# Scatter of expert results by plain f32 matmuls on one copy, a reordered front, and a last matrix taken by columns

**Profiler page.** One profiled execution on the slowest core, in us unless ns is written; L12 is line 12 of the kernel. 1 busy time (PEld: TensorE's weight loads), 2 busy tenths in 40 slices (PEclk: granted clock), 3 DMA queues, 4 the chain that ended last, 5 costly groups with the idle time before them and its releaser, 6 DMA issues.

```text
span 1180.7 us, 13100 instructions
## 1 busy us (share of the span) xinstructions
PE 1139.1 (96%) x5369; PEld 509.3 (43%) x5369; DVE 404.8 (34%) x618; ACT 242.4 (21%) x416; POOL 32.8 (3%) x44
## 2 busy tenths in 40 slices
PE   8999999999999999999999999999999999999996
PEld 7887788863333333333333333333333333333332
DVE  6766654742222333222222222222222222222223
ACT  6756466360000110001000000000000000000000
POOL 1001230200000000000000000000000000000000
PEclk9999999999999999999999999999999999999998
DMA  9553336898999999999999999999999999999994
GB/s 379 214 214 143 143 143 227 353 381 360 425 435 427 430 435 430 427 430 435 429 432 434 431 430 431 436 427 431 435 430 432 432 433 427 432 435 429 432 429 166
DMA packets 21230, 449.27 MB, mean 381 GB/s; under 512 B 2736, under 2 KB 2864, under 8 KB 4944
## 3 DMA queue, kind: packets, MB, share of 16 engines
q1 hardware_dynamic: 21056, 448.82, 90.0%
q10 hardware_dynamic: 144, 0.02, 0.0%
HBM read 447.78 MB, written 1.05 MB: 380 GB/s over the span
## 4 chain that ended last, share of the span: by engine, by line
PE 68%; DMA 28%; ACT 2%; DVE 2%; issue 1%; DVEq 0%; SPq 0%
PE psum L1038 24%; DMA ring_b<-in_w_gate_up 17%; PE psum L862 15%; PE psum L1054 14%; DMA ring_a<-in_w_gate_up 7%; PE psum L1009 4%; DMA ring_b<-in_w_down_p 3%; PE psum L1026 3%; PE psum L1075 2%; PE psum L1015 1%; PE psum L1046 1%; ACT stage_r L561 1%; PE psum L1020 1%; PE psum L840 1%; DVE stage_r L1315 1%
## 5 line engine op out<-in xcount | busy, mean ns | idle before, releaser
L1038 PE MATMUL psum<-ring_b,buffers 128*64 128x512 f32 x1632 | 365.3, 601 | 19.3 <-DMA ring_b<-in_w_gate_up 18.4
L1038 PEld LDWEIGHTS psum<-ring_b,buffers 128*64 128x64 f32 x1632 | 116.2, 138 | 251.9 <-issue 224.6
L1054 PE MATMUL psum<-ring_b,buffers 128*64 128x512 f32 x832 | 186.2, 600 | 2.1 <-DMA ring_b<-in_w_down_p 2.1
L1536 DVE SCALAR_TENSOR_TENSOR x_sb<-psum,wgt,x_sb 128x1024 f32<-128x1024 f32 x63 | 80.1, 1271 | 235.5 <-PE psum L1075 235.5
L862 PE MATMUL psum<-stage_r,model_r 128*128 128x512 f32 x576 | 139.9, 399 | 3.4 <-ACT gate_ca L621 2.0
L779 ACT ACTIVATE buffers<-buffers 128x512 f32<-128x512 f32 x32 | 20.2, 631 | 542.4 <-DVE buffers L1528 542.4
L862 PEld LDWEIGHTS psum<-stage_r,model_r 128*128 128x128 f32 x576 | 107.9, 190 | 28.1 <-issue 3.1
L1054 PEld LDWEIGHTS psum<-ring_b,buffers 128*64 128x64 f32 x832 | 58.3, 138 | 111.4 <-issue 111.4
L1315 DVE TENSOR_TENSOR stage_r<-ring_a,stage_r 128x1024 fp32r<-128x1024 f32 x72 | 90.4, 1274 | 46.0 <-ACT stage_r L561 46.0
L1545 DVE TENSOR_TENSOR y_parts<-psum,y_parts 128x512 fp32r<-128x512 f32 x32 | 22.1, 692 | 216.2 <-ACT y_parts L561 216.2
L1038 PE MATMUL psum<-ring_a,buffers 128*64 128x512 f32 x416 | 91.8, 594 | 3.5 <-DMA ring_a<-in_w_gate_up 3.5
(11 more groups left out here) (175 smaller groups left out, 634.9 us busy)
## 6 DMA issues: line engine op xcount, KB each, us to landing
ring_b<-in_w_gate_up SPq DMA_DIRECT2D x44, 4096.0 KB, 39.3
ring_b<-in_w_down_p SPq DMA_DIRECT2D x24, 4096.0 KB, 38.9
ring_a<-in_w_gate_up SPq DMA_DIRECT2D x12, 4096.0 KB, 38.8
ring_b<-in_w_gate_up SPq DMA_DIRECT2D x14, 2048.0 KB, 10.1
ring_a<-in_w_in_p SPq DMA_DIRECT2D x11, 2048.0 KB, 7.7
ring_a<-in_w_down_p SPq DMA_DIRECT2D x5, 4096.0 KB, 39.4
ring_a<-in_w_br_p SPq DMA_DIRECT2D x3, 2048.0 KB, 7.8
ring_b<-in_w_down_p SPq DMA_DIRECT2D x3, 2048.0 KB, 18.0
```

The lines of the kernel that those rows point to most:

```text
L1038: last = mm(bank[SLOTS * side:SLOTS * (side + 1), :], xg[:, x_chunk(kc):x_chunk(kc) + SLOTS], w[:, c, col + 512 * side:col + 512 * (side + ...
L1054: last = mm(ps_y[SLOTS * half:SLOTS * (half + 1), :], hT_sb[:, P * c + SLOTS * k:P * c + SLOTS * (k + 1)], w[:, c, 512 * half:512 * (half ...
L1536: v.scalar_tensor_tensor(x3[:, t, :], src, wgt[:, bass.ds(e + E * t, 1)], x3[:, t, :], ALU.mult, ALU.add).then_inc(summed, 1)
```

**Old kernel.**

| | before |
|---|---|
| time, median of 3 | 1180.89 us (1180.8 to 1183.97) |
| time of the profiled execution | 1182.38 us |
| its span | 1180.7 us |
| TensorE matmul busy | 1139.1 us (96%) |
| VectorE busy | 404.8 us (34%) |
| ScalarE busy | 242.4 us (21%) |
| read from memory | 447.78 MB, 380 GB/s over the span |
| TensorE waiting for weight loads of experts | 18.4 + 3.5 + 2.1 us |
| chain that ended last | PE 68%, DMA 28%, ACT 2%, DVE 2% |

**Task.**

```python
h = rms_norm(x, g_mix); proj = h @ w_in                      # (256,1024) @ (1024,6144)
...
x = x + merged @ w_out
x = x + moe_ffn(rms_norm(x, g_ffn), w_router, b_router, w_gate_up, b_gate_up, w_down, b_down)

def moe_ffn(...):                                            # D = F = 1024, E = 32, TOP_K = 4
    top_logit, top_e = top_k(xt @ w_router + b_router, 4); top_w = softmax(top_logit)
    for each expert e, over the tokens that chose it:
        h1 = xb @ w_gate_up[e] + b_gate_up[e]                # w_gate_up[e] is 1024 x 2048
        y  = swiglu_clamped(h1) @ w_down[e] + b_down[e]      # w_down[e] is 1024 x 1024
        out[token] += y * top_w[token, e]
```

**Patch.** The scatter reads one f32 copy of the result (`y_sb`) and takes two f32 matmuls for a token tile instead of four in f32r; VectorE's remainder is gone. Two of the ten half buffers (8 and 2) are filled between the front's loads. The first input and weight loads are cut finer, the first step is split in two. In the heads one gate group and two reciprocals change places, GpSimd scales one quarter of the normalised tokens, two of the four bias products move behind the token transposes, and the down bias moves from expert 0 to expert 1. The last two experts' loads are waited for in halves and parts, and the last down matrix is stored by column halves, so that each half is multiplied, copied, scattered, added and stored by itself.

```diff
@@ -83,7 +83,7 @@
     PAIRS = RING // 2
     assert TURN * PER_EXPERT % PAIRS == 0 and (E - 2) % TURN == 0
 
-    HALF_ORDER = [2, 3, 0, 4, 5, 1, 9, 8, 6, 7]
+    HALF_ORDER = [3, 0, 4, 5, 1, 9, 7, 6]
     ORDER = [1, 2, 0, 4, 3]
 
     with ExitStack() as ctx:
...
+        up_tail, down_tail = ([sem(f"{n}_tail{half}") for half in range(m)] for n, m in (("up", 2), ("down", 3)))
+        last_y = sem("last_y")
+        DOWN_TAIL = [(0, 0, 4), (1, 0, 2), (1, 2, 4)]
+        LAST_CHUNK = PER_EXPERT * E - 1
         ring_free = sem("ring_free")
         pool_const, masks_done, dve_const = sem("pool_const"), sem("masks_done"), sem("dve_const")
...
             x_tiles = x[0].rearrange("(t p) d -> p t d", p=P)
             first = cube(slot(0), KC)
-            sp.dma_start(x_raw[:, 0:4, :], x_t[:, 0:4, :]).then_inc(xt_in[0], 16)
-            sp.dma_start(first[:, 0:2, :], front[0][0][:, 0:2, :]).then_inc(first_in, 16)
-            sp.dma_start(first[:, 2:4, :], front[0][0][:, 2:4, :]).then_inc(second_in, 16)
-            sp.dma_start(x_raw[:, 4:8, :], x_t[:, 4:8, :]).then_inc(xt_in[1], 16)
-            sp.dma_start(first[:, 4:8, :], front[0][0][:, 4:8, :]).then_inc(ring_full[0], 16)
+            w_first = front[0][0]
+            sp.dma_start(x_raw[:, 0:2, :], x_t[:, 0:2, :]).then_inc(xt_in[0], 16)
+            sp.dma_start(first[:, 0:2, :], w_first[:, 0:2, :]).then_inc(step_in[0], 16)
+            sp.dma_start(x_raw[:, 2:4, :], x_t[:, 2:4, :]).then_inc(xt_in[1], 16)
+            sp.dma_start(first[:, 2:4, :], w_first[:, 2:4, :]).then_inc(step_in[1], 16)
+            sp.dma_start(x_raw[:, 4:8, :], x_t[:, 4:8, :]).then_inc(xt_in[2], 16)
+            sp.dma_start(first[:, 4:6, :], w_first[:, 4:6, :]).then_inc(step_in[2], 16)
+            sp.dma_start(first[:, 6:8, :], w_first[:, 6:8, :]).then_inc(ring_full[0], 16)
+
+            def buffer_left(b):
+                if b < FRONT_RING or b == RING - 1:
+                    sp.wait_ge(lo_done, steps_through_chunk(max(n for n in range(NFRONT) if front_buffer(n) == b)))
+                elif b == 2:
+                    sp.wait_ge(step_done, S_BR)
+                elif b == 3:
+                    sp.wait_ge(step_done, steps_through(BR_GROUP + 3))
+                elif b == 4:
+                    sp.wait_ge(step_done, steps_through(BR_GROUP + 5))
+                    sp.wait_ge(pool_added, 2)
+                elif b == 5:
+                    sp.wait_ge(tb_done, TB_MERGED + 4)
+                elif b == 6:
+                    sp.wait_ge(x_sum, 1)
+                    sp.wait_ge(logits_done, 1)
+                elif b == 7:
+                    sp.wait_ge(step_done, STEPS)
+                else:
+                    sp.wait_ge(s_done, ALL_HEADS)
+
+            def fill_half(b):
+                buffer_left(b)
+                a = slice(CHUNK * (b % 2), CHUNK * (b % 2 + 1))
+                sp.dma_start(pair(b // 2)[:, a], src_early(ORDER.index(b // 2))[:, a]).then_inc(pair_full[b // 2], 16)
 
             for n in (*range(1, EARLY), NFRONT - 1, *range(EARLY, NFRONT - 1)):
                 src, c = front[n]
+                if n == NFRONT - 1:
+                    fill_half(8)
+                if n == NFRONT - 2:
+                    fill_half(2)
                 if n == NFRONT - 1:
                     sp.wait_ge(pv_done, ALL_HEADS)
                 elif n >= FRONT_RING:
...
@@ -478,12 +504,20 @@
             with sp.Fori(1, TURNS) as turn:
                 for r in range(1, TURN + 1):
                     loads_of(turn, r)
-            loads_of(TURNS, 1)
-            last_chunk = PER_EXPERT * E - 1
-            sp.wait_ge(ring_free, 2 * (last_chunk - PAIRS + 1))
-            for n, (half, c0, c1) in enumerate(LAST_PARTS):
+            sp.wait_ge(ring_free, 2 * (chunk_at(E - 1, 0) - PAIRS + 1))
+            sp.dma_start(pair(chunk_buffer(chunk_at(1, 0))), up_src(E - 1, 0)).then_inc(pair_full[chunk_buffer(chunk_at(1, 0))], 16)
+            for half in range(2):
+                a = slice(CHUNK * half, CHUNK * (half + 1))
+                sp.wait_ge(ring_free, 2 * (chunk_at(E - 1, 1) - PAIRS) + half + 1)
+                sp.dma_start(pair(chunk_buffer(chunk_at(1, 1)))[:, a], up_src(E - 1, 1)[:, a]).then_inc(up_tail[half], 16)
+            for n, (half, c0, c1) in enumerate(DOWN_TAIL):
                 a = slice(CHUNK * half + D * c0, CHUNK * half + D * c1)
-                sp.dma_start(pair(chunk_buffer(last_chunk))[:, a], down_src(E - 1)[:, a]).then_inc(down_full[n], 16)
+                sp.wait_ge(ring_free, 2 * (chunk_at(E - 1, 2) - PAIRS) + half + 1)
+                sp.dma_start(pair(chunk_buffer(chunk_at(1, 2)))[:, a], down_src(E - 2)[:, a]).then_inc(down_tail[n], 16)
+            for n, (q, c0, c1) in enumerate(LAST_PARTS):
+                a = slice(CHUNK * q + 512 * c0, CHUNK * q + 512 * c1)
+                sp.wait_ge(ring_free, 2 * (LAST_CHUNK - PAIRS) + q + 1)
+                sp.dma_start(pair(chunk_buffer(LAST_CHUNK))[:, a], w_down_l[:, a]).then_inc(last_full[n], 16)
 
 
...
-            for n, (t, a) in enumerate(((0, slice(0, D)), (1, slice(0, 512)), (1, slice(512, D)))):
-                sp.wait_ge(summed, NT * E + n + 1)
-                sp.dma_start(out[0][t * P:(t + 1) * P, a], x3[:, t, a]).then_inc(out_done, 16)
-            sp.wait_ge(out_done, 16 * 3)
+            for q in range(2):
+                for t in range(NT):
+                    sp.wait_ge(summed, NT * E + NT * q + t + 1)
+                    sp.dma_start(col_part(out[0][t * P:(t + 1) * P, :], q),
+                                 col_part(x3[:, t, :], q)).then_inc(out_done, 16)
+            sp.wait_ge(out_done, 16 * 2 * NT)
 
 
...
+            pool.wait_ge(x_rstd, 1)
+            nc.gpsimd.tensor_scalar(by_chunks(h2[:, 1, 512:1024]), by_rows(x3[:, 1, 512:1024]),
+                                    rstd[:, SS_X2SUM + 1:SS_X2SUM + 2], None, ALU.mult).then_inc(h2_last, 1)
 
 
...
                 for i in range(split[0], min(upto, STEPS)):
                     n, j = chunk_part(i)
-                    if i < 2:
-                        act.wait_ge((first_in, second_in)[i], 16)
-                    elif j == (2 if n == 0 else 0):
+                    if i < 3:
+                        act.wait_ge(step_in[i], 16)
+                    elif j == (3 if n == 0 else 0):
                         act.wait_ge(ring_full[front_buffer(n)], fills(n))
                     if i >= STAGES:
                         act.wait_ge(step_done, i - STAGES + 1)
-                    copy(stages[i % STAGES][0], step_weights(i)).then_inc(hi_done, 1)
+                    if i == 0:
+                        copy(stages[0][0][:, 0, :], step_weights(0)[:, 0, :]).then_inc(first_hi, 1)
+                        copy(stages[0][0][:, 1, :], step_weights(0)[:, 1, :]).then_inc(hi_done, 1)
+                    else:
+                        copy(stages[i % STAGES][0], step_weights(i)).then_inc(hi_done, 1)
                     split[0] = i + 1
 
...
@@ -627,8 +671,8 @@
 
             act.wait_ge(cols_in, 16)
             for m in range(KC // 2):
-                if m % 2 == 0:
-                    act.wait_ge(xt_in[m // 2], 16)
+                if m < 3:
+                    act.wait_ge(xt_in[m], 16)
                 raw_chunk(hT, x_raw, G_MIX, m)
                 high_parts(m + 1)
             for c, n in ((G_Q, DH), (G_QM, MDH)):
...
+                if s == 3:
+                    gate_out(0)
                 for h in head_at(s):
                     exps(h)
                 for h in head_at(s - TO_OUTPUT):
                     if not is_moba(h) or h % 2 == 1:
                         head_out(h)
                 high_parts(S_GATE + s + 1 + STAGES)
-                if s % 4 == 3:
+                if s % 4 == 3 and s > 3:
                     gate_out(s // 4)
                 if s == YA_STEP:
...
             act.wait_ge(x_rstd, 1)
             for t in range(NT):
-                for half in range(2):
+                for half in range(2 - t):
                     a = slice(512 * half, 512 * (half + 1))
                     copy(by_chunks(h2[:, t, a]), by_rows(x3[:, t, a]),
                          scale=rstd[:, SS_X2SUM + t:SS_X2SUM + t + 1]).then_inc(h2_done, 1)
...
-                if isinstance(e, int) and e == E - 1:
-                    act.wait_ge(ring_free, 2 * PER_EXPERT * E)
-                else:
-                    act.wait_ge(ring_free, e * (2 * PER_EXPERT) + 2 * (chunk_at(1, UP_CHUNKS) + 1))
-                copy(y_hi, ps_y).then_inc(y_out, 1)
+                if isinstance(e, int) and e == 0:
+                    act.wait_ge(scattered, NT)
+                act.wait_ge(ring_free, e * (2 * PER_EXPERT) + 2 * (chunk_at(1, UP_CHUNKS) + 1))
+                copy(y_sb, ps_y).then_inc(y_out, 1)
 
             def sigmoid(e):
...
             y_copy(E - 3)
             sigmoid(E - 1)
+            act.wait_ge(hT_done, E)
+            copy(hT_last, ps_hT).then_inc(hT_out, 1)
             y_copy(E - 2)
-            hidden_out(E - 1)
```

(173 more changed lines are left out.)

56 lines of the change are left out of this document (19 added, 37 removed).

**Estimate beforehand.** The weight stream was taken to pace the experts at 29.1 us each, TensorE almost level; the stream ending about 7 us earlier and a tail shorter by 10 or 11 us gave 1163 us, range 1156 to 1171.

**Effect.** The kernel now needs 0.68% less time.

| | before | after |
|---|---|---|
| time, median | 1181.31 us (1180.80 to 1183.97, 4 runs) | 1173.88 us (1172.95 to 1174.41, 4 runs) |
| ratio | | 0.9932, 95% interval 0.9915 to 0.9949 |
| time of the profiled execution, its span | 1182.38, 1180.7 us | 1172.95, 1171.1 us |
| TensorE matmul busy | 1139.1 us (96%) | 1154.2 us (99%) |
| chain of waits: TensorE, transfers | 68%, 28% | 85%, 11% |

The kernel is 7.4 us faster by the medians (0.7%, clear of the noise), 9.6 us by the two profiled spans.

What follows compares the result with a forecast made beforehand.

Steps and rivals of the forecast that it cites:

- The weight stream: Load of expert weights: it would end about 7 us earlier, near 1154 us.
- Two resources almost level: In the experts: weights take 29.1 us each, TensorE 28.0 with the longer scatter, so the scatter only uses up slack.
- The price of the scatter: Scatter in each expert: two f32 matmuls side by side take about 1.0 us, plus 0.7 us an expert.
- strongest counter-case: Scatter matmuls run in sequence, 1.9 us each time; period 29.8 us, time about 1215 us; chance of slower 0.04.
- The front: Before the experts: 1.4 us from bias products leaving the routing path, 1 from the split first step, 2 from reordered heads.
- The earlier half buffers: Two half buffers loaded earlier gain only 1 to 2 us, as the full stream then waits for the first expert's matmuls.
- The gap in the stream: In expert 0: moving the down matrix's bias out closes a gap of about 2 us in the weight stream.
- The tail: After the last byte: pieces and column halves leave some 9 to 10 us instead of 20, minus 10 or 11.

**Why the prediction was wrong.**

**What the measured gain is made of.** The kernel became 7.4 us faster, where some 18 were forecast. The main cause of the gain is the new order in the attention heads: with that order alone put back the kernel took 1178.31 us instead of 1173.88, so 3 to 4 of the 7.4 us are its (4.4 by the medians, 3.2 by the traces, which also show 1.6 us of half clock that are not the order's). The new tail gives 2 to 4 (with the old tail put back 1176.97 us: 3.1 by the medians, 2.1 by the ratios, 3.9 by the spans). In the two traces, which lie 9.6 us apart, three stretches at half the granted clock that before has and after has not make up 4.6 us (1.6 in the heads, 1.3 in the routing, 1.7 in a down product near the end); the first step and the new scatter take some 2 us back. The main cause of the shortfall is the tail: 10 to 11 us were expected of it, and the stretch behind the last byte became 5.5 us shorter. The weight stream gave 4 us where 7 were expected.

**Two resources almost level (right).** The forecast said that TensorE's work and the weight stream run side by side at about 28 and 29 us an expert, so that a longer scatter uses up slack and costs nothing there. The period of TensorE rose from 27.36 to 28.14 us, and its waits for weights fell from 24 us to 4.1. With the new scatter alone put into the old kernel the time was 1179.99 us, where 24 us more would have shown as 1205. What follows from two limits so close, the forecast left out at the end (see the tail below).

**The price of the scatter (right).** Two f32 matmuls, each on 64 rows of its own and into a bank of its own, were expected to run side by side in 1.0 us; one scatter takes 1.06 us. The strongest counter-case, that they run in sequence at 1.9 us, did not come; that is what the down bias takes, two f32 matmuls on the same rows, 1.91 us. The Trainium skill, "TensorE: Matmul & The Clock Gate", section "Part 3: Packing small matmuls — row/col tiling", says that matmuls placed on different row groups of the array overlap; the trace agrees, 1.06 against 1.91 us.

**The front (right as a sum, by luck of its terms).** Expected were 1 us from the split first step, 2 from the heads and 1.4 from the routing; the first product of expert 0 starts 4.6 us earlier (260.49 instead of 265.10 us). The heads gave most of it: two waits of 2.0 and 1.2 us went but for 0.2 (with the old order put back they returned), and at their end, 4.0 us earlier than before, the trace of before had also lost 1.6 us in one step at half the granted clock (4.61 us for 12 matmuls, else 3.0). The first step gave nothing: its matmuls start 1.0 us earlier (7.68 instead of 8.69), but TensorE then waits 0.85 us for the second step's weights to be split; and with two more loads issued ahead of it the second matrix is issued at 4.42 us instead of 3.35, the chain waits for it until 17.7, and the transposes behind the first two matrices start at 31.31 us instead of 30.76. The routing, from its first product to the first of expert 0, took 11.7 us instead of 12.8, but that is the granted clock: the bias products at 256.7 us ran before at half clock, 3.20 us for what takes 1.87 at full clock, while the trace of after has no half clock there. In four variants with the new routing the clock fell in it too, and there it took 13.1 to 13.9 us. So no gain of the new routing is shown, and the expected 1.4 us were read from a row at half clock. Neither the first step nor the routing was put back by itself.

**The earlier half buffers (right in kind, the 1 to 2 us were not there).** With the two loads put back to their old place the kernel took 1174.53 us, no difference that can be measured. The ring has ten half buffers; all are full soon after 260 us, and the next load goes out only when TensorE releases the first, at 264.19 us. The stream rests in between.

**The gap in the stream (wrong).** The forecast let the move of the down bias out of expert 0 close a gap of 2 us. It closed there (290 to 295 us) and opened in expert 1, at 305 to 320 us. Summed over windows of 5 us, the kernel after is 3.17 MB ahead of the old one at 300 us (368.58 MB still to move against 371.75), at 320 us only 1.92 MB (361.28 against 363.20), which is 4.5 us at 430 GB/s, just the front's lead. The work was moved from one place where the buffers' release is awaited to another. With those four products left out the kernel took 1170.17 us, 3.7 us less, about the 3.8 us that they take. So the stream ended 4 us earlier, not 7: the front's lead alone.

**The tail (wrong, the largest miss).** The forecast put 9 to 10 us behind the last byte; there are 14.4 (1156.7 to 1171.1). What it had wrong is not the work at the very end. From the start of the last part's product to the end of the span pass 8.3 us: 1.95 us for the product, 0.48 of waiting for the copy, 1.14 for the scatter, two additions that end at 1167.44, and 3.7 us more until the store is complete. Had TensorE been waiting for the last byte, the 9 to 10 us would have held. The term that failed is one put at nothing: TensorE's lag behind the stream. TensorE begins the last part at 1162.85 us, 6 us after the stream has ended; between its last wait for weights, which ends at 1110.45, and 1164.8 it works without a pause. The forecast had said that TensorE's own work reaches about the same point as the stream, 1154, and then counted the tail from the stream alone. Its own numbers give more, as an estimate: a first product 4.4 us before the old 265.10, 32 periods of 28.0 us and 3.8 us of down bias make 1160 to 1161. Where two limits lie this close, the end starts from the later one: cutting loads into parts shortens a wait for data, and here little of it was left to shorten.

The runs bear this out. With the old two-part scatter put back for all experts but the last, 0.39 us shorter each time, the last part starts 2.6 us earlier and the time was 1172.14 us (against 1173.88, a difference that the times alone don't resolve); with four late scatters, 4.2 us of TensorE, left out it was 1171.20 us, and waits for data, 1.1 us, appeared again. So in this stretch the new scatter costs what it costs nowhere else, about 2 us, and behind it the data are the next limit within 3 us. With the old tail put back 18.3 us stand behind the stream's end instead of 14.4, so the new tail is worth 3.9 us in the traces; the other 1.6 of the 5.5 us match the 1.7 us that one down product lost at half clock in the trace of before (8.78 us instead of 7.09), which no edit of the tail was made to save.

**What to carry to other kernels.**

When a profile shows two resources level, sum each of them to the very end and take the later one at every step; a saving at the end counts only as far as the other one lets it. A load that is issued earlier gains nothing where the ring is full before the first release in any case: what matters is that release, and any work that is moved has to leave the whole stretch in which releases are awaited, not just the place where the gap was seen. A heavier but simpler operation is free where the engine waits anyway, and is paid for behind its last wait. And a price read at half the granted clock, as that of the bias products was, is no saving that can be counted on.

**What the runs showed of the hardware.**

The granted clock of TensorE fell to half in short stretches that differ between executions of the same instructions. Around the routing (252 to 263 us) it was 0.50 for 3 to 7 us in before and in five of the variants, and 1.00 throughout in the kernel after and in two others, which moved the first release of a buffer by about 1.5 us (264.19 us in the kernel after, 265.64 with the half buffers late, whose heads ended at the same time). A wait of 2.08 us before the down product at 1153.62 us was followed by a stretch at 0.50, half of 2.4 GHz, that cost 1.7 us; the same product behind waits of 1.68 and 1.67 us in two variants ran at full clock. But the length of the wait does not decide it. Of the gate and up products of before that stand behind a wait of 1.72 to 1.76 us, three took 8.78 us and nine 7.09. Two of them that follow each other:

```profile
881.35 7.09 PE L1038 MATMUL psum<-ring_b,buffers 128*64 128x512 f32 x32 [1.75 <-DMA ring_b<-in_w_gate_up]
```

```profile
910.50 8.78 PE L1038 MATMUL psum<-ring_b,buffers 128*64 128x512 f32 x32 [1.73 <-DMA ring_b<-in_w_gate_up]
```

Over whole executions the clock goes with the waits: before, whose TensorE waits 24 us for weights, had a mean granted clock of 0.985 to 0.993 in 25 executions beside the variants, the variant with the old scatter and 20 us of waits 0.990 to 0.994 in four, and the old kernel with the new scatter alone and 6 us of waits 0.995 to 0.999 in ten. The Trainium skill, "TensorE: Matmul & The Clock Gate", section "What's actually happening", says that the engine's clock is throttled by default and that activity releases it; the half clock behind waits agrees. In the routing stretch of before the trace shows no wait ahead of the fall at 256 us, and no run here tells why one execution falls and another with the same gaps doesn't.
